# A two-block transformer kernel: an overflow flag with its own event, expert arms in the other order, two-tile first banks, and post-norm scaling moved to ScalarE

**Trace summary.** The page is one execution under the profiler, slowest core; times in us unless marked ns, Lnnn a source line. Parts: engine busy times, 40 slices in busy tenths (PEclk is TensorE's granted clock), DMA queues, the critical chain, the costliest instruction groups (busy, mean ns, idle before and its releaser), DMA issues. The chain is left out here.

```text
span 1850.0 us, 19905 instructions
## 1 busy us (share of the span) xinstructions
PE 1730.0 (94%) x7804; PEld 1196.9 (65%) x7804; DVE 815.8 (44%) x1542; ACT 426.3 (23%) x680; POOL 20.3 (1%) x23
## 2 busy tenths in 40 slices
PE   4999979999989998799999898899999899899997
PEld 4767843333367677333334587688887668688886
DVE  6765542232237665422331358476652362333301
ACT  4233311111142332111110452412201322322200
POOL 0000000000000000000000000000000000000000
PEclk9999979999999998899999999899999999999998
DMA  9456529999942655499999355377674122244240
GB/s 402 174 208 243 231 111 372 421 416 417 421 185 92 257 221 205 166 386 404 422 421 424 142 211 217 165 295 287 265 312 182 68 98 108 91 167 151 95 157 23
DMA packets 54101, 445.34 MB, mean 241 GB/s; under 512 B 6256, under 2 KB 6384, under 8 KB 6384
## 3 DMA queue, kind: packets, MB, share of 16 engines
q1 hardware_dynamic: 54000, 443.96, 60.4%
HBM read 442.89 MB, written 1.05 MB: 240 GB/s over the span
## 5 line engine op out<-in xcount | busy, mean ns | idle before, releaser
L439 PE MATMUL bank<-normed,weight_ring 128*128 128x256 f32 x1664 | 369.2, 384 | 8.0 <-ACT normed L1896 8.0
L439 PEld LDWEIGHTS bank<-normed,weight_ring 128*128 128x128 f32 x1664 | 319.2, 193 | 53.3 <-DVE normed L1222 9.1
L1267 DVE SCALAR_TENSOR_TENSOR ada_acc<-weight_ring,c_act,ada_acc 128x512 f32<-128x512 f32 x336 | 252.5, 751 | 19.1 <-DMA weight_ring<-weights 4.9
L824 PE MATMUL bank<-weight_ring,arena 128*64 128x512 f32 x1024 | 244.3, 601 | 1.7 <-DVE arena L1230 1.7
L1900 ACT ACTIVATE arena<-bank 128x512 f32<-128x512 f32 (+1 forms) x144 | 82.6, 574 | 688.1 <-PE bank L1174 151.4
L1230 DVE COPY arena<-bank 128x512 f32<-128x512 f32 (+3 forms) x136 | 78.9, 580 | 328.1 <-PE bank L744 100.1
L1896 ACT ACTIVATE arena<-bank,parameter_table 128x256 f32<-128x256 f32 (+1 forms) x182 | 101.6, 558 | 433.4 <-PE bank L439 205.1
L1222 DVE SCALAR_TENSOR_TENSOR arena<-bank,parameter_table,arena 128x255 f32<-128x255 f32 (+2 forms) x236 | 113.7, 482 | 178.0 <-ACT arena L1896 171.3
L511 PE MATMUL bank<-normed,weight_ring 128*128 128x256 f32 (+1 forms) x736 | 175.5, 394 | 9.1 <-ACT normed L1896 4.6
L511 PEld LDWEIGHTS bank<-normed,weight_ring 128*128 128x128 f32 (+1 forms) x736 | 136.8, 191 | 37.7 <-issue 6.4
L1174 PE MATMUL bank<-arena,weight_ring 128*128 128x256 f32 x704 | 154.8, 380 | 0.0
(11 more groups left out here) (154 smaller groups left out, 1503.8 us busy)
## 6 DMA issues: line engine op xcount, KB each, us to landing
weight_ring<-weights SPq DMA_DIRECT2D x310, 1024.0 KB, 9.7
weight_ring<-weights SPq DMA_DIRECT2D x43, 2048.0 KB, 9.2
weight_ring<-weights SPq DMA_DIRECT2D x16, 1408.0 KB, 6.5
parameter_table<-table SPq DMA_DIRECT2D x1, 3167.0 KB, 25.6
residual<-x_t SPq DMA_DIRECT2D x1, 1024.0 KB, 12.9
y_t<-residual SPq DMA_DIRECT2D x1, 1024.0 KB, 3.9
parameter_table<-table SPq DMA_DIRECT2D x1, 223.5 KB, 2.7
weight_ring<-weights SPq DMA_DIRECT2D x2, 32.0 KB, 17.3
```

The source lines that it names most:

```text
L439: ins = pe.matmul(bank[0:width, (m - m0) * T:(m - m0 + 1) * T], w[:, k, m * P:m * P + width], rhs[:, k, :], start=(k == 0), stop=(k == nk ...
L824: ins = pe.matmul(bank[64 * j:64 * j + 64, :], mo.gath[:, half, k, rows:rows + 64], wv[:, 2 * kk + j, :], start=(k == 0), stop=(k == KT - 1))
L1267: vec.scalar_tensor_tensor(out=acc, in0=w, scalar=c_act[:, c_at + k:c_at + k + 1], in1=acc, op0=ALU.mult, op1=ALU.add).then_inc(*ADA.tick( ...
```

**Timings so far.**

- median of 3 runs: 1852.9 us (1850.21 to 1853.1)
- profiled execution: 1851.79 us, span 1850.0 us
- TensorE (PE) busy: 1730.0 us, 94% of the span
- VectorE (DVE) busy: 815.8 us, 44%
- ScalarE (ACT) busy: 426.3 us, 23%
- mean granted clock of TensorE: 0.968 of full speed
- HBM traffic: 445.34 MB, mean 241 GB/s

**Reference program.**

```python
def first_block(...):
    for layer in range(2):
        mod = silu(c) @ w_ada[layer] + b_ada[layer]      # shift, scale, gate, twice
        h = rmsnorm(x, norm_mix_g[layer]) * (1 + sc_mix) + sh_mix
        x = x + g_mix * token_mixer(h, ...)
        h = rmsnorm(x, norm_ffn_g[layer]) * (1 + sc_ffn) + sh_ffn
        x = x + g_ffn * hierarchical_moe(h, ...)
    return rmsnorm(x, final_norm_g)

def hierarchical_moe(h, ...):
    g_idx = argmax(t @ w_grp + b_grp)                    # one of 4 groups
    top_logit, top_idx = top_k(exp_logits[g_idx], 2)     # two of its 8 experts
    y = sum over the experts e of combine[e] * ((silu(t @ w_gate[e]) * (t @ w_up[e])) @ w_down[e])

def second_block(...):
    for i in range(2):
        h = rmsnorm_2(x, norm_g[i, 0]) * (1 + sc_m) + sh_m
        y = (rglru_mixer, gla_mixer)[i](h, ...)
        x = x + gt_m * rmsnorm_2(y, norm_g[i, 1])
        h = rmsnorm_2(x, norm_g[i, 2]) * (1 + sc_f) + sh_f
        y = conv_ffn(h, ...)
        x = x + gt_f * rmsnorm_2(y, norm_g[i, 3])
    return x
```

**Patch.**

- Routing: the overflow flag gets an event of its own, and TensorE and ScalarE load it on that event (VectorE still behind the slots). The two pick masks are made before the branch. The gathered arm is now the first, the dense one the second, and the mean of squares of the next norm is inside both arms at TensorE.
- First banks of a stage: the two tiles of the bank are accumulated side by side, with a wait before each input tile, in the place of one tile after the other. In the GLA stage the first bank is also interleaved with the narrow gate projection.
- Post-norms: ScalarE reads each projection bank twice, once to square it, once to scale it by gain times gate; VectorE multiplies by rstd and adds, two tiles in one instruction, and no longer squares.
- The log/exp table of ScalarE is loaded once at the start and by the stages, not in `inverse`.
- The output leaves in four transfers, each behind its pair of tiles.

```diff
             def feature_bank(w, m0, ncols, rhs, nk, bank, *events, norm=None):
-                for m in range(m0, min(m0 + 2, tiles)):
+                ms, ks = range(m0, min(m0 + 2, tiles)), range(nk)
+                for m, k in [(m, k) for m in ms for k in ks] if norm is None else [(m, k) for k in ks for m in ms]:
                     width = min(P, ncols - m * P)
-                    for k in range(nk):
-                        if norm is not None and m == m0:
-                            pe.wait_ge(*at("h", norm, k))
-                        ins = pe.matmul(..., start=(k == 0), stop=(k == nk - 1))
+                    if norm is None:
+                        start = k == 0
+                    else:
+                        start = k == 0 and m == m0
+                        pe.wait_ge(*at("h", norm, k))
+                    ins = pe.matmul(..., start=start, stop=(k == nk - 1), skip_group_check=norm is not None)
...
             def mixer(l):
-                project(4)
+                project(3)
...
             def gathered_experts(l):   # TensorE
+                pe.wait_ge(*at("h_tok", l))
                 pe.wait_ge(*at("pick", l))
+                group_rows(0, 0, banks[6])
+                pe.wait_ge(*at("slot", l))
                 send(0, banks[5])
-                group_rows(0, 0, banks[6])
                 group_rows(0, 1, misc)
...
             def moe(l):   # TensorE
-                pe.wait_ge(*at("slot", l))
-                pe.wait_ge(*at("h_tok", l))
+                pe.wait_ge(*at("overflow", l))
                 flag = pe.value_load(overflow[0:1, 0:1])
...
+                def arm_ends():
+                    pe.sem_inc(PE.sem, n0 + top - PE.n)
+                    PE.n = n0 + top
+                    PE.mark(("experts", l))
+                    pe.wait_ge(*at("ada", 12 * (l + 1) + 3))
+                    mean_square(norm, range(KT), banks[2])
-                with pe.If(flag > 0):
-                    dense_experts(l)
...
+                with pe.If(flag < 1):
+                    gathered_experts(l)
+                    pe.wait_ge(*PE.now())
+                    arm_ends()
...
                 with pe.Else():
-                    gathered_experts(l)
+                    dense_experts(l)
...
+                    arm_ends()
...
             def moe(l):   # VectorE
-                ts(overflow[:, :], mo.cmb[:, 0, 0:1], 0.0, None, ALU.is_gt, None)
+                ts(overflow[:, :], mo.cmb[:, 0, 0:1], 0.0, None, ALU.is_gt, None, ("overflow", l))
...
                 reduce(mo.slot[:, :, :], mo.rank[:, :, :], ALU.add)
+                for b in range(2):   # moved here from gathered_experts
+                    ts(mo.pick[:, b, :], col("slot_no", 0, N_SLOTS), mo.slot[:, b, :], None, ALU.is_equal, None,
+                       *[("pick", l)] * b)
...
-                with vec.If(flag > 0):
-                    dense_experts(l)
+                with vec.If(flag < 1):
+                    gathered_experts(l)
...
-            def square_y(n, y, m, count, ready): ...
-            def gated_residual(n, m, y, gain, gate_at, known):
+            def gated_gain(n, m, gain, gate_at, known):
                 vec.wait_ge(*at("ada", known))
-                tt(col2, m[:, gate_at:gate_at + 8], gain, ALU.mult)
+                tt(small[:, 8:16], m[:, gate_at:gate_at + 8], gain, ALU.mult, ("gain", n))
+            def residual(n, y):
+                inv = rstd.unsqueeze(1).broadcast_to([P, 2, T])
                 vec.wait_ge(*at("rstd", n))
-                for k in range(KT):
-                    stt(y[:, k, :], y[:, k, :], col2[:, k:k + 1], rstd, ALU.mult, ALU.mult)
-                    tt(x[:, k, :], x[:, k, :], y[:, k, :], ALU.add, ("x", n + 1, k))
+                for g in range(4):
+                    tiles = slice(2 * g, 2 * g + 2)
+                    tt(y[:, tiles, :], y[:, tiles, :], inv, ALU.mult)
+                    tt(x[:, tiles, :], x[:, tiles, :], y[:, tiles, :], ALU.add, ("x", n + 1, 2 * g), ("x", n + 1, 2 * g + 1))
...
             def inverse(n, bank):   # ScalarE
-                logs()
                 sc.wait_ge(*at("ms", n, KT - 1))
...
             def moe(l):   # ScalarE; the same turn of its arms
-                sc.wait_ge(*at("slot", l))
+                sc.wait_ge(*at("overflow", l))
...
+            def leave(n, y, m, bank, *events):
+                count = bank.shape[1]
+                act(squares[:, m:m + count, :], bank, ACT.Square, *[("sq", n, m + j) for j in range(count)])
+                sc.wait_ge(*at("gain", n))
+                for j in range(count):
+                    act(y[:, m + j, :], bank[:, j, :], ACT.Identity, *(events if j == count - 1 else ()),
+                        scale=small[:, 8 + m + j:9 + m + j])
-            def project_out(stage, y):
+            def project_out(stage, y, n):
...
-                    copy(y[:, 2 * g:2 * g + 2, :], pairs(banks[g][:, :]), ("proj_copy", stage, g))
+                    leave(n, y, 2 * g, pairs(banks[g][:, :]))
             def residual_squares(n):
-                for k in range(KT):
-                    square_x(n + 1, k, 1, ("x", n + 1, k))
+                for k in range(0, KT, 2):
+                    square_x(n + 1, k, 2, ("x", n + 1, k + 1))
...
-            sp.wait_ge(*at("finished"))
-            sp.dma_start(out, x.rearrange("p k t -> p (k t)")).then_inc(s_out, 16)
+            for g in range(4):
+                sp.wait_ge(*at("x", 13, 2 * g + 1))
+                sp.dma_start(out[:, 2 * g * T:(2 * g + 2) * T], ...).then_inc(s_out, 16)
```

More of the change, by code:

```diff
@@ L433, in feature_bank @@
                 tiles = -(-ncols // P)
-                for m in range(m0, min(m0 + 2, tiles)):
+                ms, ks = range(m0, min(m0 + 2, tiles)), range(nk)
+                for m, k in [(m, k) for m in ms for k in ks] if norm is None else [(m, k) for k in ks for m in ms]:
                     width = min(P, ncols - m * P)
-                    for k in range(nk):
-                        if norm is not None and m == m0:
-                            pe.wait_ge(*at("h", norm, k))
-                        ins = pe.matmul(bank[0:width, (m - m0) * T:(m - m0 + 1) * T], w[:, k, m * P:m * P + width],
-                                        rhs[:, k, :], start=(k == 0), stop=(k == nk - 1))
+                    if norm is None:
[3 more added lines that the diff above has]
+                        pe.wait_ge(*at("h", norm, k))
+                    ins = pe.matmul(bank[0:width, (m - m0) * T:(m - m0 + 1) * T], w[:, k, m * P:m * P + width], rhs[:, k, :],
+                                    start=start, stop=(k == nk - 1), skip_group_check=norm is not None)
                 ins.then_inc(*PE.tick(*events))
@@ L491, in in_halves @@
             def in_halves(l):
+                first = piece(("in", l, UNITS[0]), KT)
+                pe.wait_ge(*landed("in", l, UNITS[0]))
+                feature_bank(first, 0, 2 * P, h, KT, mix_bank(UNITS[0]), ("in", l, UNITS[0]), ("used", "in", l, UNITS[0]),
+                             norm=NORM_OF["mix", l])
+                yield
                 for n, u in enumerate(UNITS):
+                    if n == 0:
+                        continue
                     tokens = u in ("tok0", "tok1")
@@ L508, in in_halves @@
                             else:
-                                if n == 0 and part == 0:
-                                    pe.wait_ge(*at("h", NORM_OF["mix", l], k))
                                 ins = pe.matmul(bank[0:width, part * T:(part + 1) * T], w[:, k, part * P:part * P + width],
@@ L990, in moe @@
                 n0, up, down, ada = PE.n, GATE_UP.n, DOWN.n, ADA_SUM.n
-                with pe.If(flag > 0):
+                norm = NORM_OF["moe", l] + 1
+                def arm_ends():
[8 more added lines that the diff above has]
+                    arm_ends()
+                ends = PE.n, GATE_UP.n, DOWN.n, ADA_SUM.n
+                PE.n, GATE_UP.n, DOWN.n, ADA_SUM.n = n0, up, down, ada
+                with pe.Else():
                     dense_experts(l)
@@ L995, in moe @@
                     pe.wait_ge(*ADA_SUM.now())
[L996 to L999, removed]
-                    gathered_experts(l)
[L1001 to L1008, removed]
+                    arm_ends()
+                assert ends == (PE.n, GATE_UP.n, DOWN.n, ADA_SUM.n)
                 PE.mark(("end", "p", "moe", l))
@@ L1077, in gla @@
                 w_z = col("gla_w_z", 0, KT * GLA_RANK).rearrange("p (k n) -> p k n", k=KT)
+                first = piece(("gla_in", 0, 1), KT)
+                pe.wait_ge(*landed("gla_in", 0, 1))
                 for k in range(KT):
@@ L1081, in gla @@
                                     stop=(k == KT - 1))
-                ins.then_inc(*PE.tick(("gla_z",)))
+                    if k == KT - 1:
+                        ins.then_inc(*PE.tick(("gla_z",)))
+                    for m in range(2):
```

(63 more changed lines are left out.)

**Effect.** Faster: a run takes 1.4% less time than it did.

The changed kernel takes 1826.7 us (median of 4 runs, 1821.57 to 1827.77) against 1852.2 us. The ratio is 0.9859, 95% interval 0.9846 to 0.9872, or 26 us less (24 to 28.5).

The account below looks back on a forecast made before the run. The prediction took TensorE to bound the kernel (busy 94% of the span), so gains come only where it stands still. Savings of 4.5 + 8 + 1.5 + 2 + 2 = 18 us gave 1835 us, range 1827 to 1843.

Parts of the forecast that it names:

- Routing, forecast 6 less 1.5 us: At the expert branch: 3 us saved per layer, 6 in all, less 1.5 for the jump over the dense arm.
- the 3 us per layer at the start of the arms: In routing: flag read about 2.2 us earlier, masks made ahead, gathered arm directly after the branch; 3 us less per layer.
- The jump at the arm's end: Behind the gathered arm: the jump over the dense arm now falls there and costs 1.5 us.
- First banks, forecast almost nothing: At the stages' first banks: accumulating two tiles side by side brings almost nothing.
- the reading of the matmuls' waits: Three first banks waited 8.0 us together, at most 2.8 us each, taken as their first tile's wait alone.
- Norms after the projections, forecast 13.5 us: Post-norm part: 8 us from double tiles, 1.5 from squares at ScalarE, 2 from table loads, 2 from output in quarters.
- The double tiles: Residual after the projections: four double tiles in place of eight tiles, 2 us less in each of four stages, 8 in all.
- the output in quarters: At the kernel's end: output sent in quarters behind the tiles, where it left 4.3 us before the end; 2 us less.
- The table loads: At the norms: the 1.28 us load ahead of the logarithm goes, mostly covered by matmuls; 0.3 us perhaps seven times, 2.
- the 2.4 us forecast there (2 and 0.4): After the RG-LRU projection: 2 us from the residual in double tiles, some 0.4 from moving the last square to ScalarE.
- The feared slow case: Six first banks, now waiting before every tile, stay at the lower clock level: 24 us lost, 1859 us; slower had chance 0.04.
- its 4 us per bank: Loss assumed at each of the six first banks if it stays at the lower clock level, 24 us in all.

**Why the prediction was right on the direction and too small.**

The direction was right, and most of the sum. The changed kernel took 26 us less (24 to 28.5) where 18 were forecast. The three parts, each put alone into the old kernel, took 11.9 us (norms after the projections), 7.8 us (routing) and 3.3 us (first banks) off, 23.0 together; each has an interval of about 2.5 us to either side, so their sum agrees with the whole. The main causes of the faster kernel are the shorter norms after the projections and the routing, and the intervals don't say which is the larger. The forecast failed at two terms, the routing and the first banks.

- **Routing, forecast 6 less 1.5 us, measured 7.8 us (5.4 to 10.4).** The step that failed is the 3 us per layer at the start of the arms. The forecast priced the earlier flag and masks, and counted the turned arms only as a jump at their end. In the old kernel TensorE took 20.95 us in layer 0 and 21.53 in layer 1 from its first rank matmul (it numbers the tokens of each expert) to its first gate/up matmul with an expert's weights. With flag and masks alone, arms in the old order, this stretch lost 2.4 and 3.4 us, about those 3 us per layer. Turning the arms as well gave as much again: 15.48 and 15.35 us, 11.6 us off in the two layers. The idle time that the old profile put down to TensorE's own issue (7 us) held the way to the second arm: 4.13 us from the last slot reduction to the first expert matmul in layer 0, and 1.84 us with the arms turned alone. In layer 1 VectorE had the same wait, 3.91 us of "issue" before its masks.
- **The jump at the arm's end, forecast 1.5 us, measured 1.8.** From the last scatter group to the next mixer takes 14.56 us in the changed kernel, 12.79 before; layer 1 pays nothing (20.40 against 20.60). The forecast gave no working for its 1.5 us, so the size is luck. TensorE's own jump is covered there, since the mean of squares for the next norm is issued ahead of it; the 1.8 us in layer 0 go with VectorE, which stands 5.70 us of "issue" before its first addition to the residual, where before it waited 3.97 us for TensorE. With the arms turned alone and the mean behind them the mean began 2.4 us later in either layer and then ran longer; the two layers paid 7.5 us there, and that kernel was 2.6 us slower than the one before.
- **First banks, forecast almost nothing, measured 3.3 us alone (1.1 to 5.6) and 3 to 5 us in the whole.** The step that failed is the reading of the matmuls' waits, where only the wait for the first tile stands, as if the rest of the bank were not paced by the norm. The weight loads showed a 0.3 us wait per tile. At TensorE's full clock the pacing costs time: with the clock at 1.00 on both sides the new order took 1.1 us off the first mixer's first 80 matmul instructions (18.56 to 17.44), and inside the change 0.8 and 1.1 us off the first stretches of matmuls of the second mixer (18.27 to 17.44) and of RG-LRU (28.99 to 27.86). Near the lower level it costs none: the feed-forward part behind RG-LRU took 29.55 us for its first stretch with the new order and 29.56 without, both at 0.57 in the first 4 us.
- **What sets the clock at these places stays open.** In the first 4 us after the norm the old kernel had a granted clock of 0.50 to 0.65 at five of its six first banks, and 0.50 to 0.66 with the new banks alone; the changed kernel's trace shows 1.00 at five of six, and without its new banks 1.00 at three. A shorter wait ahead doesn't settle it: in the last feed-forward part TensorE waited 2.31 us with and without the new banks (before 2.83), and the clock was 1.00 with them (704 matmuls in 152.19 us) and 0.60 without (153.75; the old kernel 153.98). Part of it differs from one execution to the next: at the first mixer, after the same wait of 1.79 us, it was 1.00 in the old kernel and 0.57 in the kernel with the routing alone, which is the same up to there. The traced execution of the changed kernel is also the fastest of its four, so its 1.00 at five places need not hold in the others.
- **Norms after the projections, forecast 13.5 us, measured 11.9 (9.3 to 14.3).** The sum came near in part by luck: the stages that it priced gave 10.0 us in the trace, and the stretches behind the norms, which it didn't count, gave more, such as 38.05 to 35.72 us at the start of GLA, where the granted clock was 1.00 in the first 4 us in the place of 0.60. The double tiles gave 1.83 us after RG-LRU (8.36 to 6.53 us, forecast 2), the output in quarters 1.7 (4.3 to 2.6 us, forecast 2). The table loads, forecast 2 us, gave 0.1 us at each of the two norms ahead of the mixtures (3.53 to 3.44 us from the last mean-square group to the first routing matmul), where they are all that changed: the last mean-square matmuls cover them. At the second mixer's norm they gave 0.5 us (7.80 to 7.28 us from the mean to the first matmul, with this part alone). After RG-LRU, TensorE's mean of squares at a clock of 0.55 took 6.54 us and ScalarE waited 2.28 us for it, so of the 2.4 us forecast there (2 and 0.4) 0.9 came.
- **The feared slow case** (the banks held at the lower clock, 1859 us) did not come: a bank at the lower clock lost nothing against the old order there (29.55 and 29.56 us behind RG-LRU). The forecast had no row for its 4 us per bank.

The Trainium skill, in Runtime: NRT & Kernel Launch, section "Instruction fetch mechanics", says that a taken branch whose target is not in the current window of fetched instructions stalls for a fetch. The traces agree in kind: 4.13 us to the second arm, 1.84 us to the first, and a like stall behind the arm once it is followed by a long jump. No run here shows that the stall is a fetch.

The Trainium skill, in ScalarE: Activation LUTs, section "What ACT_TABLE_LOAD costs", gives some 1283 ns for the load and 1380 ns more for a drain at each switch to a different set. The load agrees, 1.28 us; the drain doesn't show: where the old kernel turns to the table of Silu, in the mixer of layer 0, the load starts at 104.08, 0.02 us behind the instruction before it, and the next instruction starts at 105.37, 0.01 us behind the load.

**What to carry to other kernels.**

When an engine stands idle for "issue" beside a branch, ask which side of the branch the common case is on and where the jump goes: putting the common arm first moved the stall behind the arm here, and paid only with work that others wait for (the next norm's mean) issued before that jump. Ask it for each engine: TensorE's jump was covered, VectorE's was not. Read the weight loads' waits, not only the matmuls', before calling a bank unpaced. An order that removes a pacing wait gained here only where TensorE was at its full clock, so price it by the granted clock of that stretch; that a shorter pause ahead brings the full clock is not shown. A sum of parts that comes out near can hide a term that was not counted, so compare it stretch by stretch.

**What the runs showed of the hardware that was not expected.**

- The way past the dense arm cost TensorE about the same at either side: 2.3 us ahead of the gathered arm in layer 0 (4.13 less 1.84), and 2.4 us behind it in both layers where nothing covers it (the mean begins 7.37 us after the last scatter group in the place of 4.99 and 5.00). The longer mean at a lower clock made it 4.0 and 3.4 us there.
- Of two layers with the same program VectorE took 1.27 us from slots to masks in one and 3.91 us in the other; with the arms turned it was 0.79 and 0.58 us.
- A matmul record can span the wait of its successor's weights: before, the matmul side shows no idle time inside the mixer's first bank while its weight loads stand 0.3 us for every tile.
- In the GLA stage, at a granted clock of 1.00, interleaving the first bank with a projection onto 16 columns went with a first stretch 0.6 us longer (36.35 us, and 35.72 in two traces without it).
